# The latents' normalisation of a two-layer transformer kernel moved ahead of the context attention, and norms respread over two later attentions

## The chip, the cores and the metric

The kernel runs on the 8 cores of one Trainium2 chip, without any exchange between them. Each core computes 1024 context tokens (4 of 32 prompts) and a quarter (256 tokens) of one latent sequence, with all the weights. The metric is the device time in microseconds of the slowest core; lower is better.

## The reference, cut to what matters

```
for layer in (0, 1):                       # both streams share the weights
    m = silu(cond) @ mod_w + mod_b         # 6 parameters per channel: sh1 sc1 g1 sh2 sc2 g2
    h = rms_norm(x, norm_g[0]) * (1 + sc1) + sh1
    mixed = mixer(h)                       # layer 0: conv + differential attention
                                           # layer 1: grouped attention with a sink
    x = x + g1 * rms_norm(mixed, norm_g[1])
    h = rms_norm(x, norm_g[2]) * (1 + sc2) + sh2
    f = (silu(h @ w_gate) * (h @ w_up)) @ w_down
    x = x + g2 * rms_norm(f, norm_g[3])
```

D is 1024, the FFN's hidden size 2816, layer 0 has 4 heads of 2x64, layer 1 has 16 heads of 64 on 4 key heads. In layer 0 the latents attend to all 1024 latents of their sequence and 256 cached tokens; in layer 1 to a band of 128 on either side and the cache.

## The kernel before

**Streams.** Activations lie transposed, channels on partitions, 8 chunks of 128 channels. A core works on three groups of 512 tokens: g = 0 and 1 are the context, g = 2 is the latents' window (its own 256 tokens with 128 on each side). A fourth group, called `xt` and after normalisation `aT`, holds the other 512 latents of the sequence; only layer 0's keys, values and convolution edges need it. `xT` is the residual (fp32), `hT` the normalised input (bf16), `M` a 48 KB scratch in which keys, values, mixer outputs and much else lie one after the other.

**Engines.** Each engine has its own program, written out by hand in the same order of steps. A step waits for named events, and every instruction of an engine waits behind the one ahead of it. Small jobs are generators; `pull(job, n)` puts the next n units of a job between the steps of another one. What sets the order is thus the places of the `pull` calls, which stand alike in the programs of TensorE (PE), ScalarE (ACT) and VectorE (DVE).

**A norm** (`norms`, 22 units): unit 0 makes the root of the sum of the branch's output on ACT; units 1 to 8 scale it and add it to the residual on DVE (`added`, lines 1429 and 1431); 2 to 9 square the new residual on ACT (line 969); 4 to 11 sum the squares over channels with a ones matmul (`sum_part`, line 394); 12 is the second root; 13 to 20 scale on DVE (line 1421), 14 to 21 add the shift on ACT (`shifted`, line 987).

**Weights.** GpSimd's queue loads the weights in the fixed order of `PIECES` into a ring of 12288 elements per partition: three large pieces (4096: `modw`, `w_in`, `w_out`, `w_q`) or six of the FFN's gate/up (2048), eight of its down pieces (1408). A load waits until all pieces that lay where it goes are used. One rule breaks the turn of the ring: the first down piece of an FFN's second half always starts at 0. The 24 `modw` pieces (`mod_piece`, line 414: 32 matmuls of 2 columns) give the parameters m, 12 for each layer; pieces 10 and 11 of a layer give g2, which only the norm after the FFN reads.

**Stages that the change touches**, in order:

- *Layer 0's projections*: q, k, v of the context. Meanwhile `xe` (the window) is loaded, squared, summed during the k projection, and scaled and shifted during the v projection.
- *Context attention of layer 0*, 16 iterations (`p0_scores`, `p0_exp`, `p0_out`, `heads_apart`, `head_root`, `heads_normed`, `turned`), with the convolution (`p0_conv`) and 8 `mod` pieces between. `xt` is loaded here, into the half of M from which the values were stored, and normalised by `prenorm2`, one unit in each of iterations 5 to 15.
- *Latents' attention of layer 0*, 80 steps u (`s0_scores`, `s0_out`, `s0_taps`), between which the two contexts' norms (`both`, 44 units, 2 of them ahead) go one unit a step, so all in the first 42 steps, and the 12 mod pieces of layer 1 at the steps of `S0_MODS`.
- *Layer 0's FFN*: contexts first; the latents' part is a job `fs` (`ffn_window`, 60 units and a tail), half of which is pulled beside the norms after the contexts' FFN.
- *Layer 1's attentions*, `attn1(0)`, `attn1(1)` (32 iterations each) and `attn_s1` (the latents, 16). In `attn1(0)` the last 30 units of `fs` go in iterations 0 to 21, and then ten units of the latents' norm `ns`; in `attn1(1)` the first 12 iterations take the rest of `ns` and the output projection `out_a`, the others the latents' projections `ps` (`proj1`, 14 units); `attn_s1` takes `out_b` and the norm `na` two units at a time.

In `ps` a unit projects q or k into a PSUM bank, ACT copies it (`swap_in`), PE multiplies the copy by a permutation into a second bank (`swap`), and DVE combines both (`roped`: lines 1537, 1541, 1543). A bank is named free only by the DVE operation that reads it. Banks come from a pool in turn:

```python
pa, pb, ps = proj1(0, (0, 1, 2, 3, 4, 5)), proj1(1, (0, 1, 2, 3, 4, 5)), proj1(2, (5, 6, 7))
```

In the context attention `turned` and the mod pieces share bank 6, and `prenorm2` has bank 7:

```python
if i % 2 == 1:
    mod_piece(0, 4 + i // 2, (6,))
if i >= 2:
    turned(("O", 0, i - 2), (6,))
```

## Time and profile before

| | |
|---|---|
| median of 3 runs | 1344.14 us (lowest 1343.25) |
| the profiled execution | 1345.47 us |
| its span on the slowest core (5) | 1343.9 us |
| spans of the 8 cores | 1329.1 to 1343.9 us |
| mean granted TensorE clock of a core | 0.946 to 0.954 |
| busy on core 5: PE, ACT, DVE | 1175.4, 623.9, 526.1 us |
| matmuls on core 5 | 7570 |

The profiled execution is 1.6 us longer than its slowest core's span and 1.3 us longer than the median. The page's bars show PE at 8 to 9 tenths in most fortieths of the span, and the clock at 9 to 10 tenths but for a few places; so TensorE is the engine to watch, and the question of each stage is what keeps it waiting or slow there.

### The profile page before, as it was taken

The page shows a single profiled execution, that of the slowest core. Times are in us where ns is not written, and L with a number is a line of the kernel's source. Part 1 is how long each engine was busy: PE and PEld are TensorE (multiplying, and loading weights), DVE is VectorE, ACT ScalarE, POOL GpSimd, SP SyncE. Part 2 cuts the span into 40 slices and gives each one's busy share as a digit, 9 for nine tenths or more (in the row PEclk, how much of TensorE's full clock was granted, in tenths as well). Part 3 has the DMA queues.
Part 4 walks back from the last instruction along what each step waited for, and adds up shares of the span by engine and source line. Part 5 has one row for each costly group of instructions (what it writes and reads, how often), then busy time and mean ns, then how long its engine had stood idle before and what let it go on. Part 6 is the DMA issues. An engine that isn't in the chain of part 4 may idle for free.

```text
span 1343.9 us, 21430 instructions; the slowest of 8 cores (1329.1 to 1343.9 us)
## 1 busy us (share of the span) xinstructions
PE 1175.4 (87%) x7570; PEld 586.7 (44%) x7570; DVE 526.1 (39%) x1088; ACT 623.9 (46%) x1181; POOL 93.5 (7%) x178
## 2 busy tenths in 40 slices
PE   1589867898788999999899999968888799999995
PEld 0234433344444444444344454424445365555543
DVE  1223645752753252012257013356675421012248
ACT  2345566646777643211246459446595512221132
POOL 1000001000000101000111011001000010000000
PEclk9979988999889999999899999969888999999998
DMA  9838968354657544450477677626303054324313
GB/s 176 163 92 173 206 115 145 63 96 82 118 103 140 94 69 68 76 94 11 76 123 123 113 139 130 108 50 109 64 2 63 1 100 71 58 50 73 65 35 133
DMA packets 38008, 126.66 MB, mean 94 GB/s; under 512 B 7696, under 2 KB 10896, under 8 KB 31376
## 3 DMA queue, kind: packets, MB, share of 16 engines
q0 software_dynamic: 27104, 103.43, 46.1%
q1 hardware_dynamic: 10800, 21.85, 4.8%
q8 instruction: 64, 1.05, 0.3%
q14 instruction: 40, 0.33, 0.1%
HBM read 217.16 MB, written 11.53 MB: 170 GB/s over the span
## 4 chain that ended last, share of the span: by engine, by line
PE 72%; DMA 9%; DVE 9%; ACT 6%; issue 5%; DVEq 0%; ACTq 0%; SPq 0%; POOLq 0%
PE ps L399 38%; PE ps L504 14%; PE ps L467 5%; PE ps L405 3%; PE ps L394 2%; DVE s_tdve L1429 2%; DMA s_ring<-modw 2%; PE ps L706 2%; DMA s_m<-xt 2%; DMA s_x<-xp 1%; DVE s_x L1431 1%; PE ps L823 1%; DVE s_tdve L1421 1%; DMA v<-s_m 1%; PE ps L603 1%
## 5 line engine op out<-in xcount | busy, mean ns | idle before, releaser
L399 PE MATMUL ps<-s_h,s_ring 128*128 128x512 bf16 (+1 forms) x2736 | 572.8, 368 | 21.5 <-DMA s_ring<-w_in 9.8
L399 PEld LDWEIGHTS ps<-s_h,s_ring 128*128 128x128 bf16 x2736 | 267.5, 99 | 309.8 <-issue 46.7
L1596 DVE TENSOR_TENSOR s_r<-s_tact,ps 128x512 bf16<-128x512 f32 (+1 forms) x114 | 72.4, 636 | 364.9 <-PE ps L399 336.0
L504 PE MATMUL ps<-s_r,s_ring 128*128 128x512 bf16 (+1 forms) x912 | 188.2, 362 | 4.8 <-DMA s_ring<-w_down 4.1
L1114 ACT ACTIVATE s_tact<-ps 128x512 f32<-128x512 f32 (+1 forms) x132 | 73.8, 560 | 227.4 <-PE ps L399 227.2
L991 ACT ACTIVATE s_m<-ps 128x512 f32<-128x512 f32 (+2 forms) x128 | 70.4, 551 | 142.0 <-PE ps L504 74.4
L504 PEld LDWEIGHTS ps<-s_r,s_ring 128*128 128x128 bf16 x912 | 89.3, 98 | 95.9 <-issue 10.2
L394 PE MATMUL ps<-s_sqr,s_ones 128*128 128x512 bf16 (+1 forms) x200 | 71.0, 393 | 36.3 <-ACT s_sqr L969 35.0
L969 ACT ACTIVATE s_sqr<-s_m 128x512 bf16<-128x512 f32 (+1 forms) x104 | 60.4, 593 | 85.8 <-DVE s_m L1604 65.8
L467 PE MATMUL ps<-s_h,s_ring 128*128 128x512 bf16 (+1 forms) x384 | 86.2, 372 | 2.0 <-ACT s_m L991 1.1
L969 ACT ACTIVATE s_sqr<-s_x 128x512 bf16<-128x512 f32 (+1 forms) x96 | 56.7, 608 | 58.4 <-DVE s_x L1431 39.0
L1429 DVE SCALAR_TENSOR_TENSOR s_tdve<-s_m,s_mpar,s_rstd 128x512 f32<-128x512 f32 (+1 forms) x96 | 67.3, 701 | 35.2 <-ACT s_rstd L980 35.0
L1009 ACT ACTIVATE s_m<-ps 128x512 bf16<-128x512 f32 x112 | 62.8, 597 | 25.2 <-PE ps L693 15.5
L1009 ACT ACTIVATE s_r<-ps 128x512 bf16<-128x512 f32 (+1 forms) x112 | 58.7, 565 | 23.2 <-PE ps L823 21.6
L1421 DVE SCALAR_TENSOR_TENSOR s_tdve<-s_x,s_mpar,s_rstd 128x512 f32<-128x512 f32 (+1 forms) x88 | 60.3, 721 | 20.5 <-ACT s_h L987 14.3
L1943 POOL DMA_DIRECT2D s_ring<-w_gu x66 | 34.9, 530 | 473.7 <-PE ps L399 198.1
L1431 DVE TENSOR_TENSOR s_x<-s_x,s_tdve 128x512 f32<-128x512 f32 (+1 forms) x96 | 62.2, 647 | 10.0
L987 ACT ACTIVATE s_h<-s_tdve,s_mpar 128x512 bf16<-128x512 f32 (+1 forms) x88 | 60.2, 700 | 9.5 <-DVE s_tdve L1421 9.2
L467 PEld LDWEIGHTS ps<-s_h,s_ring 128*128 128x128 bf16 x384 | 37.4, 101 | 43.2 <-issue 8.4
L1604 DVE TENSOR_TENSOR s_m<-s_m,ps 128x512 f32<-128x512 f32 (+1 forms) x48 | 30.7, 642 | 64.2 <-PE ps L504 62.0
L414 PE MATMUL ps<-s_sc,s_ring 128*128 128x2 bf16 x768 | 22.9, 164 | 33.9 <-ACT s_sc L1145 14.6
L394 PEld LDWEIGHTS ps<-s_sqr,s_ones 128*128 128x128 bf16 x200 | 19.4, 99 | 67.3 <-issue 53.1
(129 smaller groups left out, 1052.1 us busy)
## 6 DMA issues: line engine op xcount, KB each, us to landing
s_ring<-w_gu POOLq DMA_DIRECT2D x66, 512.0 KB, 6.5
s_ring<-modw POOLq DMA_DIRECT2D x24, 1024.0 KB, 10.6
s_ring<-w_down POOLq DMA_DIRECT2D x48, 352.0 KB, 5.4
s_ring<-w_in POOLq DMA_DIRECT2D x10, 1024.0 KB, 9.9
s_ring<-w_out POOLq DMA_DIRECT2D x8, 1024.0 KB, 9.3
s_x<-xp SPq DMA_DIRECT2D x2, 2048.0 KB, 22.2
s_ring<-w_q POOLq DMA_DIRECT2D x4, 1024.0 KB, 10.2
yT<-s_x SPq DMA_DIRECT2D x16, 256.0 KB, 2.0
```

The costliest lines, as they stand in the source:

```text
L394: e.matmul(bk[:, 0:W], ones_t[:, :], SQ[(key, "sq", c)][:, 0:W], start=c == 0, stop=c == 7).then_inc(*PE_DONE.mark(*ev))
L399: m = e.matmul(out, wv[:, k, c0:c0 + 128], h[:, k, s0:s0 + W], start=k == 0, stop=k == 7)
L467: m = e.matmul(bk[:, 0:W], wv[:, k, (c % 4) * 128:(c % 4 + 1) * 128], hT[:, g, k, 0:W], start=k == 0, stop=k == 7)
L504: m = e.matmul(bk[:, 0:W], wv[:, j, :], hid(l, j, g, W), start=j == 0, stop=j == JH - 1)
L969: e.activation(out=buf[:, 0:W], in_=src, func=AF.Square, bias=0.0, scale=1.0).then_inc(*ACT_DONE.mark((key, "sq", c)))
L991: e.activation(out=out, in_=src, func=AF.Copy, bias=0.0, scale=1.0).then_inc(*ACT_DONE.mark(*marks, ("free", ev)))
L1009: e.activation(out=p[:, 0:W], in_=PS[key][:, 0:W], func=AF.Exp, bias=0.0, scale=0.125).then_inc(*ACT_DONE.mark(pkey, ("free", key)))
L1114: e.activation(out=t[:, 0:W], in_=PS[key][:, 0:W], func=AF.Silu, bias=0.0, scale=1.0).then_inc(*ACT_DONE.mark(key + ("silu",), ("free", key)))
L1421: e.scalar_tensor_tensor(t[:, 0:W], x, par(l, n, c, g), RS[(key, "rstd")][:, 0:W], ALU.mult, ALU.mult).then_inc(*DVE_DONE.mark((key, "t", ...
L1429: e.scalar_tensor_tensor(t[:, 0:W], M[:, g, c, 0:W], par(l, 2 if kind == "m" else 5, c, g), RS[(key, "rstd")][:, 0:W], ALU.mult, ALU.mult) ...
L1431: e.tensor_tensor(xT[:, g, c, x0:x0 + W], xT[:, g, c, x0:x0 + W], t[:, 0:W], ALU.add).then_inc(*DVE_DONE.mark(("x", key, c), ("free", (key ...
L1596: e.tensor_tensor(hid(l, j, g, W), TA[ks][:, 0:W], PS[ku][:, 0:W], ALU.mult).then_inc(*DVE_DONE.mark(("hid", l, g, j), ("free", ku), ("fre ...
```

## The change

1. `xt` is loaded right behind `xe`, into M[:, 2], which is free then (the small table `lam` moves to M[:, 1]). Both latent groups are normalised during the projections: the squares of `xe` go to the sigmoids and q copies, its sums to the q projection, the squares and sums of `xt` to the k projection. The scaling and the shift of both are done on DVE (`latent_rows`), between the copies of the keys; ACT's 16 shifts go away. The first exponential of the context attention now waits for all of it, as the probabilities lie over `xt`. `prenorm2` is gone from the attention, `turned` has bank 7 for its own, and the rope tables are loaded where `xt` was.
2. In the latents' attention of layer 0 the 44 norm units are spread over 76 of the 80 steps (`S0_NORMS`), 10 mod pieces over all of them, and the shifts of both norms go from ACT to DVE (`SHIFT_DVE`).
3. The pieces 10 and 11 of `modw` for layer 1 are loaded and used in layer 1's FFN, after hidden blocks 12 and 16 (`LATE_MODS`); this also moves every piece between in the ring.
4. `fs` goes one unit per iteration through all of `attn1(0)`; `ns` goes wholly into the first 15 iterations of `attn1(1)`, with `out_a`; in the other 17 `na` has a unit in each odd one and `ps` 14 units, on banks 5 and 7 only, since `na`'s sums hold bank 6; `attn_s1` takes one unit of `na`, no longer two.

```diff
@@ constants, plan
+    LATE_MODS = (12, 16)
...
-            plan_gu(l, max(j0, half * JH), half * JH + JH, 0)
+            for j in range(max(j0, half * JH), half * JH + JH):
+                plan_gu(l, j, j + 1, 0)
+                if l == 1 and j in LATE_MODS:
+                    plan_mod(1, 10 + LATE_MODS.index(j), 11 + LATE_MODS.index(j))
...
-    plan_mod(1, 0, 12)
+    plan_mod(1, 0, 10)
...
-    S0_MODS = (2, 5, 12, 22, 25, 32, 42, 45, 52, 62, 65, 72)
+    SHIFT_DVE = (("b", 0, 0), ("b", 0, 1))
+    S0_MODS = (2, 9, 17, 24, 32, 39, 47, 54, 62, 69)
+    S0_UNITS = 80
+    S0_NORMS = [((u + 1) * 2 * NORM_UNITS) // (S0_UNITS - 4) - (u * 2 * NORM_UNITS) // (S0_UNITS - 4) for u in range(S0_UNITS)]
@@ PE
-        heads0(2, "q", 1)
-        heads0(3, "k", 0, ("a", 0, 2))
+        heads0(2, "q", 1, ("a", 0, 2))
+        heads0(3, "k", 0, "aT", 1)
+        for k in (6, 7):
+            sum_part("aT", k, 512, ALL)
...
-            pull(pre_t, 1 if i >= 5 else 0)
             if i % 2 == 1:
                 mod_piece(0, 4 + i // 2, (6,))
             if i >= 2:
-                turned(("O", 0, i - 2), (6,))
+                turned(("O", 0, i - 2), (7,))
...
-            pull(both, 1)
+            pull(both, S0_NORMS[u])
...
-        ... ps = ... proj1(2, (5, 6, 7))
+        ... ps = ... proj1(2, (5, 7))
...
         for i, _ in enumerate(attn1(0)):
-            if i < 22:
-                pull(fs, 1 if i % 3 else 2)
-            else:
-                pull(fs, 1 if i == 22 else 0)
-                pull(ns, 1)
+            pull(fs, 1)
...
         for i, _ in enumerate(attn1(1)):
-            if i < 12:
-                pull(ns, 1)
+            if i < 15:
+                pull(ns, 1 if i % 2 else 2)
                 pull(out_a, 1)
             else:
-                pull(na, 1 if i == 12 else 0)
-                pull(ps, 1 if i % 3 else 0)
+                pull(na, 1 if i % 2 else 0)
+                pull(ps, 0 if i % 5 == 4 else 1)
...
             pull(out_b, 1)
-            pull(na, 2)
+            pull(na, 1)
...
+            if j in LATE_MODS:
+                mod_piece(1, 10 + LATE_MODS.index(j), (6,))
@@ ACT
+                for k in (2 * c, 2 * c + 1) if g == 0 else ():
+                    square("aT", k, 512, xtt(k), ("xin", 3))
+                if g == 0 and c == 0:
+                    rms_root(("a", 0, 2), 512)
                 if g == 1 and c == 0:
-                    rms_root(("a", 0, 2), 512)
+                    rms_root("aT", 512)
...
-                shifted(("a", 0, 2), 0, 0, 2, 4 * g + t, 512, hT[:, 2])
...
+        w.wait_ge(*ready(("aT", "h", 7)))
         p0_exp(0)
@@ DVE
+        def latent_rows(key, x, h, c0):
+            for c in (c0, c0 + 1):
+                scaled(key, 0, 1, 2, c, 512, x(c))
+            for c in (c0, c0 + 1):
+                w.wait_ge(*ready((key, "t", c)))
+                e.tensor_scalar(h[:, c, :], TD[(key, "t", c)], par(0, 0, c, 2), None, ALU.add)
...
-        for g in range(2):
-            for c in range(4):
-                keep(("k", 0, g, c), kP[g][:, c, :], M[:, g, c, :])
+        w.wait_ge(*ready(("xin", 2)))
+        for c in range(4):
+            latent_rows(("a", 0, 2), lambda k: xT[:, 2, k, :], hT[:, 2], 2 * c)
+            keep(("k", 0, 0, c), kP[0][:, c, :], M[:, 0, c, :])
+        w.wait_ge(*ready(("xin", 3)))
+        for c in range(4):
+            latent_rows("aT", xtt, hTT, 2 * c)
+            keep(("k", 0, 1, c), kP[1][:, c, :], M[:, 1, c, :])
@@ SP
         x_in(2, xT[:, 2, :, :], xe_d)
+        x_in(3, M[:, 2, :, :], xt_d)
...
-        for g in range(2):
-            e.dma_start(out=M[:, g, 4:8, :], in_=xt_d[:, g * 2048:(g + 1) * 2048]...)
-        w.wait_ge(*ready(("aT", "t", 7)))
         for i in range(4):
             e.dma_start(out=rope0[i // 2][i % 2], in_=rope_d[i])
```

The pull calls of ACT and DVE change as those of PE.

## Rows read from the trace of the kernel before

**Rows 1.** Stages, start:end, length; PE PEld DVE ACT POOL busy; clock, DMA, GB/s.

```profile
138.00:222.60 84.60, 59.78 (x982) 33.61 (x980) 50.92 (x151) 53.59 (x165) 7.13 (x13) 0.91 0.76 142
325.50:386.00 60.50, 47.32 (x521) 26.15 (x520) 47.27 (x86) 46.02 (x100) 3.17 (x6) 0.88 0.66 119
386.00:426.60 40.60, 37.85 (x498) 22.91 (x494) 16.39 (x46) 29.16 (x74) 3.69 (x7) 0.97 0.79 134
797.00:870.00 73.00, 71.59 (x422) 33.82 (x423) 23.02 (x59) 52.48 (x65) 8.71 (x17) 1.00 0.74 130
870.00:892.00 22.00, 11.00 (x81) 4.94 (x80) 17.28 (x42) 10.78 (x19) 0.26 (x1) 0.65 0.47 98
892.00:917.30 25.30, 23.21 (x130) 10.15 (x126) 6.71 (x17) 16.49 (x31) 0.73 (x2) 0.90 0.28 53
917.30:962.00 44.70, 34.29 (x292) 21.06 (x292) 29.35 (x88) 22.08 (x43) 5.18 (x9) 0.92 0.56 93
962.00:1015.00 53.00, 41.98 (x354) 23.34 (x353) 39.91 (x96) 42.79 (x88) 0.53 (x1) 0.82 0.06 11
```

**Rows 2.** The latents' loads: issues on SP's queue, ACT's wait, time to landing.

```profile
72.48 0.33 SPq L1950 DMA_DIRECT2D s_x<-xe  x1
151.40 0.91 SPq L1982 DMA_DIRECT2D s_m<-xt  x2
...
174.97 1.15 ACT L969 ACTIVATE s_sqr<-s_m 128x512 bf16<-128x512 f32 x2 [13.03 <-DMA s_m<-xt]
...
s_x<-xe SPq DMA_DIRECT2D x1, 2048.0 KB, 8.8
```

**Rows 3.** DVE's timeline, first operation of iterations 0, 5 and 15, context attention.

```profile
143.51 0.40 DVE L1494 RECIPROCAL s_den<-ps 128x2 f32<-128x2 f32 x2 [3.21 <-PE ps L618]
...
163.37 0.40 DVE L1494 RECIPROCAL s_den<-ps 128x2 f32<-128x2 f32 x2 [0.39 <-PE ps L618]
...
220.55 0.27 DVE L1494 RECIPROCAL s_den<-ps 128x2 f32<-128x2 f32 x2 [0.17 <-DVE s_ob L1510]
```

**Rows 4.** PE's timeline: slow matmuls after a wait, and a run at full clock.

```profile
222.67 6.25 PE L405 MATMUL ps<-s_ring,s_h 128*128 128x512 bf16 x16 [3.00 <-ACT s_m L1036]
...
645.84 9.96 PE L504 MATMUL ps<-s_r,s_ring 128*128 128x512 bf16 x33 [4.14 <-DMA s_ring<-w_down]
...
669.23 7.29 PE L504 MATMUL ps<-s_r,s_ring 128*128 128x512 bf16 x33
```

**Rows 5.** Timelines of ACT (a root's table load) and DVE (two shifts).

```profile
120.13 1.28 ACT L976 ACT_TABLE_LOAD   x1
121.42 0.60 ACT L976 ACTIVATE s_tact<-ps 128x512 f32<-128x512 f32 x1
...
40.25 0.88 DVE L1644 TENSOR_SCALAR s_h<-s_m,s_mpar 128x512 bf16<-128x512 f32 x2
```

**Rows 6.** Groups of instructions in the latents' attention of layer 0 (325 to 426).

```profile
L987 ACT ACTIVATE s_h<-s_tdve,s_mpar 128x512 bf16<-128x512 f32 x16 | 11.9, 742 | 0.8 <-DVE s_tdve L1421 0.8
L414 PE MATMUL ps<-s_sc,s_ring 128*128 128x2 bf16 x384 | 11.4, 163 | 0.0
```

**Rows 7.** DVE's and PE's timeline in layer 1's attentions: an addition, and projection units.

```profile
877.34 0.75 DVE L1429 SCALAR_TENSOR_TENSOR s_tdve<-s_m,s_mpar,s_rstd 128x512 f32<-128x512 f32 x1
878.20 0.69 DVE L1431 TENSOR_TENSOR s_x<-s_x,s_tdve 128x512 f32<-128x512 f32 x1
...
938.12 1.05 PE L399 MATMUL ps<-s_h,s_ring 128*128 128x256 bf16 x8
...
944.33 0.41 DVE L1537 TENSOR_TENSOR s_tdve<-ps,s_m 128x256 f32<-128x256 f32 x1
945.37 0.42 DVE L1541 TENSOR_TENSOR s_tdve<-ps,s_m 128x256 f32<-128x256 f32 x1 [0.63 <-PE ps L431]
...
946.24 0.42 DVE L1531 CAST s_h<-ps 128x256 bf16<-128x256 f32 x1
...
947.45 0.68 DVE L1537 TENSOR_TENSOR s_tdve<-ps,s_m 128x512 f32<-128x512 f32 x1
```

More of the change, by code:

```diff
@@ L442, in ln_sums @@
                     yield
-        def prenorm2(key):
-            for u in range(11):
-                if 1 <= u <= 4:
-                    for c in (2 * u - 2, 2 * u - 1):
-                        sum_part(key, c, 512, (7,))
-                yield
         def norms(post, pre, g, W, pool):
@@ L554, in glu0, with heads0 @@
                     sum_part(sums, k, 512, ALL)
-        def heads0(n, what, g, sums=None):
+        def heads0(n, what, g, sums=None, back=0):
             wv = piece(("in", 0, n), 512)
@@ L560, in heads0 @@
                 h_proj(bk, (what, 0, g, c), wv, c * 128, ("a", 0, g), hT[:, g], 0, 512, *([("used", ("in", 0, n))] if c == 3 and g == 1 else []))
-                for k in (2 * c, 2 * c + 1) if sums else ():
+                for k in (2 * (c - back), 2 * (c - back) + 1) if sums and c >= back else ():
                     sum_part(sums, k, 512, ALL)
@@ L1061, in ln_silu @@
                 yield
-        def prenorm2(key, g, x, ev, h):
-            for u in range(11):
-                if u < 4:
-                    for c in (2 * u, 2 * u + 1):
-                        square(key, c, 512, x(c), ev)
-                if u == 5:
-                    rms_root(key, 512)
-                if u >= 7:
-                    for c in (2 * u - 14, 2 * u - 13):
-                        shifted(key, 0, 0, g, c, 512, h)
-                yield
         def norms(post, pre, g, W):
@@ L1084, in norms @@
                     rms_root(pre, W)
-                if 14 <= u <= 21:
+                if 14 <= u <= 21 and pre not in SHIFT_DVE:
                     shifted(pre, l, 0 if kind == "a" else 3, g, u - 14, W, hT[:, g])
@@ L1438, in mod_end @@
         def mod_end(l, part):
-            w.wait_ge(*ready(("mraw", l, 3 if part == 0 else 11)))
+            w.wait_ge(*ready(("mraw", l, (3, 9, 11)[part])))
             m3 = mpar[l][:, :].rearrange("p (n c i) -> p n c i", n=6, c=8, i=2)
@@ L1698, in dve_program @@
         mod_end(0, 1)
+        mod_end(0, 2)
         heads_normed(("O", 0, 15))
```

88 lines of the change are left out of this document (37 added, 51 removed).

## Prediction

> **What bounds the kernel now.** I read the bars of the page first: PE is busy at 8 to 9 tenths nearly everywhere, so a stage is worth looking at only where PE's tenths or its clock fall. Then the stages by windows [rows 1], to see in each of them how much of its length is PE's work and how far the other engines are from full; then the timelines of PE, DVE and ACT at the places where PE waits. The reader is to see four things. (a) In the context attention of layer 0 PE works 59.8 of 84.6 us, and ACT waits 13.0 us for `xt` in one piece [rows 1, 2]. (b) In the latents' attention the first half takes 60.5 us and the second 40.6 for equally many steps; DVE has 47.3 us of work in the first and 16.4 in the second, ACT 46.0 and 29.2 [rows 1]: the norms lie all in the first. (c) At 645.84 PE waits 4.14 us for a down piece, and the 33 matmuls behind take 9.96 us where 33 others take 7.29 [rows 4]. (d) From 870 to 1015, in layer 1's attentions, PE works 110 of 145 us at a mean clock of 0.65 to 0.92 [rows 1]. The FFNs and projections are PE's own length, and the change leaves them alone.
>
> **Part 1, the early latents.** Iteration 0 of the context attention is at 143.51, iteration 5 at 163.37, 15 at 220.55 [rows 3]. Before the load is waited for, an iteration takes 19.86 / 5 = 3.97 us; afterwards, with `prenorm2` between, (57.2 - 13.0) / 10 = 4.4 us. After the change there is no load to wait for, no `prenorm2`, and `turned` no longer waits for the mod piece's bank; I take 3.9. What is added lies in front: a root of ACT with its table load now falls among the k projections, and its 1.28 + 2 x 0.60 = 2.5 us [rows 5] may hold up PE, as sums of squares stand right behind the projections (0 to 2.5; I take all). DVE gets 8 scalings more (0.75, from row 877.34 [rows 7]) and 16 shifts at 0.44 [rows 5], 13 us; ACT loses 16 shifts of 0.74 [rows 6], 12 us. The new wait, ACT's first exponential behind all of DVE's latent rows, has behind it all of ACT's queue and so PE's `p0_out`. DVE's work of 13 us has the k and v projections as its cover (some 28 us in which PE doesn't need DVE), so I cost it at 0; if the cover were gone it would cost up to 6. The load itself: `xe` goes out at 72.48 and lands 8.8 us later; `xt` took 174.97 - 151.40 = 23.6 us beside weights, so even then it is there at 105 [rows 2], before the k projections. So iteration 15 would come at 143.5 + 2.5 + 15 x 3.9 = 204.5 instead of 220.55: 16 us. Behind it PE starts at half clock today, 16 matmuls in 6.25 us where 0.22 each would be 3.5 [rows 4]; I count 2 of these 2.7. **18 us off.** Bounds: all iterations at 4.4 give 8; at 3.5 (PE's own work) with the clock 25. SP's queue loses a wait of `xt`, and the rope tables come earlier: nothing waits for them.
>
> The Trainium skill (ScalarE: Activation LUTs, What ACT_TABLE_LOAD costs) charges a switch with the load and a drain, about 2.66 us in all. In the trace the load takes 1.28 and the next activation starts 1.29 after it began [rows 5]. By the page the front would cost 3.9 and not 2.5, and the forecast would be 1.4 later; I go by the row.
>
> **Part 2, the spread norms.** The stage is 60.5 + 40.6 = 101.1 us [rows 1]. PE's work in it is 47.3 + 37.9 = 85.2; two mod pieces of 11.4 / 12 = 0.95 leave it [rows 6]; a mean clock of 0.88 and 0.97 [rows 1] means that 14.5 + 2.4 = 17 us were at half clock, which cost up to 8.5, I take 6.5. So 76.8 us are left at full clock. DVE: 63.7 + 16 x 0.44 = 70.7. ACT: 75.2 - 11.9 = 63.3 [rows 1, 6]. No engine has more than PE, but all come near. In the second half PE is busy 0.93 of the time, with the others half idle; in the first half 0.78, with both at 0.77. Spread, DVE is at 0.81 of 87. I take 0.88, between the ends and nearer to the second half, since the units are now 1.7 steps apart and a square, a sum and an addition no longer wait for one another: 76.8 / 0.88 = 87. **14 us off**, bounds 0.93 and 0.78: 18 to 3.
>
> **Part 3, the two late mod pieces.** Their 1.9 us come back in layer 1's FFN, where PE waits for nothing: **1.9 on**. The ring shifts by two large pieces, that is by a third of a turn. In layer 0's FFN the first down piece of the second half, forced to place 0, lies today over gate/up block 20, and the next over 21, so the queue can't load the second before the last block is used. Counted through the new order, the first lies over block 18, the second over 19, the third and fourth over 20. PE then has four down pieces, 9 us of work, while the others land: the 4.14 us wait and the 2.7 us of slow clock behind it go [rows 4]. **6.8 off**; nothing if the wait only moves to the fifth piece. In layer 1's FFN every load keeps three or more blocks of lead.
>
> **Part 4, layer 1's attentions.** Four pieces [rows 1]. `attn1(0)` is 73.0 + 22.0 = 95 us. In its last ten iterations only 11.0 us of PE's work at a clock of 0.65 is done, 0.7 us each at full clock; DVE's 17.3 us hold them up. With one unit of `fs` each the same PE work fills it: 73 + 7 + 2 for the last turns = 82, **13 off**. The first part of `attn1(1)`, 25.3 us, gets three iterations and ten units of `ns` more: PE 23.2 + 2, ACT 16.5 + 8, DVE 6.7 + 11.5 + 3 [rows 1, 7]; 30 us, **4.7 on** (2 to 12). The second part, 44.7 us: a unit of `ps` takes DVE 946.24 - 944.33 = 1.91 us today, of which 0.63 waits for PE's swap, and the heads 947.45 - 946.24 = 1.21 in each odd iteration [rows 7]; this chain is the stage. With banks 5 and 7 the projections all fall on bank 7 and the swaps on 5. So a projection waits until DVE's first operation has freed the one before, and the swap stands behind the projection: DVE's gap grows by a projection, 0.9 (1.05 with its tail [rows 7]), twice that for the two k units: 8 x 0.9 + 2 x 1.8 = 10.8. Eight additions of `na` at 1.44 stand ahead of the unit in DVE's queue, 11.5. Three iterations leave, -2.1. 44.7 + 10.8 + 11.5 - 2.1 = 65: **20 on**. Bounds: 45, if additions and projections fill DVE's 15 idle us, and 80, if PE also falls to its lower clock. `attn_s1`, 53.0: ACT loses a root and seven squares, 42.8 to 37, DVE 11.5 of 39.9; at ACT's share of today, 0.81, that is 46: **7 off** (4 to 12). Part 4 in all: 13 - 4.7 - 20 + 7, **5 on**.
>
> **Sum.** -18 - 14 + 1.9 - 6.8 + 5 = -31.9. The profiled execution took 1345.5, so 1313.6; it stood 1.3 above the median: **1312**.
>
> **The rivals.**
> - *The two banks cost little.* If DVE's additions fill the gaps that the projections leave, the second part of `attn1(1)` takes 48 and not 65: 1295. For it: DVE is idle 15 of 44.7 us. Against: its order is fixed, the addition stands before the operation that frees the bank.
> - *Spreading gives back little.* All three engines near full wait for one another: the latents' attention at 0.78 takes 98, the context's iteration 4.4: 11 and 10 us of the gain are gone, 1333. For it: today's first half. Against: there the norms have one unit each step.
> - *The latents are not early.* If the second 2 MB holds up the weights of the k projection, what part 1 gains is paid in front: 1330. Against: 23.6 us at the loaded rate still end before 105 [rows 2].
> - *Slower: the lower clock takes the latents' attention.* Its work is spread so that PE has a short gap at every scores and output matmul; the stage's clock is already 0.88 in the first half [rows 1]. With all its 76.8 us of work at 1.2 GHz it takes 154 in place of 87: 1379. It decides from 32 / 76.8, 42% of the stage's matmul work at the lower level; below that the kernel is still faster than before. Against: 17 of 101 us are low today, right after longer waits. The Trainium skill (TensorE: Matmul & The Clock Gate, A second HAM failure mode: psum-queue depth-cycling) describes this case: going through PSUM banks each iteration with frequent micro-idles makes the clock go back and forth between its two levels.
>
> **How the numbers follow.** Forecast 0.45 (its own range 1300 to 1323), two banks cheap 0.20, little from spreading 0.22, latents not early 0.05, lower clock 0.04, something else 0.04. Two per cent, about what a measurement of this kernel can tell from no change, is 27 us: 1317 and 1371. Seven tenths of the forecast and nearly all of the first rival lie below 1317: faster 0.58; slower only by the last: 0.03; same 0.39. The range reaches from the first rival's inner side with part 1 at its bound, 1288, to the second, 1334.
>
> **What would show it.** The context attention: no wait of ACT for `xt`, iterations of 3.9 us, the stage 66 us long. The latents' attention: 87 us, periods of ten steps all alike, DVE and ACT at 0.7 to 0.8. No DMA wait at the second half's first down pieces. `attn1(0)` 82 us; in `attn1(1)` PE's projections of `ps` waiting for DVE's line of the cosine product, 65 us; `attn_s1` 46. I am wrong if part 4 as a whole gains, if the ring's wait only moves, or if the clock falls in stages that were at 1.0.

## The result and the profile after

The changed kernel takes 1348.55 us (median of 6 runs, 1347.54 to 1349.65) against 1344.74 for the kernel before in the same session; the ratio is 1.0033, 95% interval 1.0020 to 1.0046. It is no faster, by this interval a little slower, and 36.5 us above the forecast of 1312, outside its range. The profiled execution took 1349.6 us (span 1347.9, core 4); before it was 1345.5 (span 1343.9). In some executions the cores of one die, or of both, had a lower clock and the time was 2 to 14% longer; every ratio in this document leaves those out.

The two timelines of PE were cut at the same instructions, on core 5 before and core 4 after. All lengths in us:

```
stage, from / to the first matmul of        before   after   change   forecast
start / scores of context attention, layer 0 138.3   142.3     +4.0   } -18
context attention / latents' v               84.3     70.6    -13.7   }
latents' projections / out projection        66.7     71.1     +4.4      0
out projection / latents' attention          36.4     38.3     +1.9      0
latents' attention / its last sums          101.4    101.7     +0.3    -14
layer 0's FFN, layer 1's projections        369.4    360.4     -9.0     -6.8
attn1(0) / out projection of layer 1         97.6     83.2    -14.4    -13
attn1(1) / latents' projection               28.4     34.5     +6.1     +4.7
latents' projection / attn_s1                39.4     64.4    +25.0    +20
attn_s1 / FFN of layer 1                     64.8     63.0     -1.9     -7
FFN of layer 1 to the end of the span       317.1    318.4     +1.3     +1.9
sum                                                            +4.0    -31.9
```

These cuts lie some us beside those of [rows 1], so a forecast is put to the row that holds most of its stage; the forecast's sum has part 4's +4.7 rounded to +5. The table is of one core each. Over the eight cores of the same two executions the means move alike: the front +4.2, the context attention -12.9, the latents' attention -0.4, the stretch with layer 0's FFN -5.7, the second part of `attn1(1)` +24.1. The second part takes 38.0 to 40.9 us on the cores before and 62.2 to 64.7 after.

First by windows of the changed kernel, core 4, for the stages that moved: window, its length, then busy us and instructions of PE, weight loads, DVE, ACT and POOL, granted clock, DMA share, GB/s.

```profile
142.30:212.90 70.60, 58.30 (x974) 32.69 (x974) 46.96 (x145) 44.49 (x151) 7.51 (x13) 0.90 0.79 149
212.90:284.00 71.10, 59.54 (x320) 26.57 (x321) 45.12 (x84) 36.68 (x61) 2.65 (x5) 0.96 0.55 94
284.00:322.30 38.30, 34.69 (x153) 14.58 (x154) 0.67 (x1) 20.80 (x37) 1.06 (x2) 0.94 0.28 42
322.30:424.00 101.70, 85.07 (x949) 48.05 (x947) 69.45 (x146) 65.72 (x156) 5.82 (x11) 0.90 0.63 113
784.40:867.60 83.20, 78.80 (x504) 37.63 (x504) 29.66 (x85) 58.27 (x76) 8.98 (x17) 1.00 0.71 122
867.60:902.10 34.50, 28.26 (x181) 13.14 (x180) 22.52 (x49) 26.96 (x50) 4.30 (x7) 0.91 0.68 123
902.10:966.50 64.40, 42.88 (x246) 24.40 (x245) 34.45 (x86) 20.15 (x40) 2.14 (x4) 0.62 0.24 42
966.50:1029.50 63.00, 54.07 (x428) 32.40 (x427) 35.89 (x89) 45.48 (x98) 1.05 (x2) 0.78 0.09 15
```

The reader is to see the clock column: `attn1(0)`, which ended at 0.65 before [rows 1], is at 1.00 throughout, and the seventh row, the second part of `attn1(1)`, is at 0.62, the lowest of the stages.

The context attention answers to [rows 3]. PE's timeline of the changed kernel (start, duration, engine, line, operation, in brackets the idle time before it and its releaser): the two waits among the k projections, then two of the three iterations that meet a new diagonal's turn, then the end of the stage.

```profile
116.77 0.90 PE L401 MATMUL ps<-s_sqr,s_ones 128*128 128x512 bf16 x2 [1.53 <-ACT s_sqr L967]
120.75 0.89 PE L401 MATMUL ps<-s_sqr,s_ones 128*128 128x512 bf16 x2 [0.93 <-ACT s_sqr L967]
...
176.80 0.65 PE L620 MATMUL ps<-s_r,s_m 128*128 128x129 bf16 x8 [1.16 <-DVE s_m L1495]
178.50 3.12 PE L605 MATMUL ps<-s_r,s_diag 64*64 64x512 bf16 x32 [1.05 <-DVE s_m L1476]
...
194.00 0.65 PE L620 MATMUL ps<-s_r,s_m 128*128 128x129 bf16 x8 [1.17 <-DVE s_m L1495]
195.69 3.23 PE L605 MATMUL ps<-s_r,s_diag 64*64 64x512 bf16 x32 [1.05 <-DVE s_m L1476]
...
212.88 0.38 PE L412 MATMUL ps<-s_ring,s_h 128*128 128x512 bf16 x1 [4.04 <-DVE s_m L1476]
```

From 178.50 to 195.69 four iterations take 17.2 us, 4.3 each: every fourth one has two waits for DVE (2.2 us together), and behind them a convolution of 3.1 us in place of 1.9, part of it at the lower clock. In the kernel before four iterations take 17.8 us, 4.5 each, from 186.53 to 204.37. PE waits for DVE there too, at the end of the stretch:

```profile
202.67 0.65 PE L618 MATMUL ps<-s_r,s_m 128*128 128x129 bf16 x8 [2.05 <-DVE s_m L1502]
204.37 3.47 PE L603 MATMUL ps<-s_r,s_diag 64*64 64x512 bf16 x32 [1.05 <-DVE s_m L1483]
```

The attention became 13.7 us shorter and the wait for `xt` was 13.0 [rows 2]: the load went, and the iterations became little shorter.

Next, what the forecast had at nothing. PE's timeline at layer 0's out projection:

```profile
278.47 0.38 PE L429 MATMUL ps<-s_m,s_permb 128*128 128x512 bf16 x1 [0.62 <-ACT s_m L1001]
284.02 2.29 PE L467 MATMUL ps<-s_h,s_ring 128*128 128x512 bf16 x5 [5.17 <-DVE s_tdve L1534]
```

L1534 is DVE's product of the rotated q with the sine, which reads the last swap. Before, the same matmul started without a wait. The same 24 matmuls take 7.44 us from here and 5.34 before.

In the latents' attention the shortened list of the mod pieces (L421) in PE's timeline; the third, sixth and seventh lie on steps 17, 39 and 47:

```profile
345.94 0.97 PE L421 MATMUL ps<-s_sc,s_ring 128*128 128x2 bf16 x32 [1.99 <-ACT s_h L1025]
354.38 0.95 PE L421 MATMUL ps<-s_sc,s_ring 128*128 128x2 bf16 x32
...
374.26 0.94 PE L421 MATMUL ps<-s_sc,s_ring 128*128 128x2 bf16 x32 [0.61 <-ACT s_h L1025]
386.19 0.94 PE L421 MATMUL ps<-s_sc,s_ring 128*128 128x2 bf16 x32 [1.83 <-ACT s_h L1025]
```

L1025 is ACT's read of the transposed head before, in bank 6, the bank of the mod pieces. No mod piece waited for it before.

At the second half's down pieces, which answer to the 4.14 us in [rows 4], PE runs on:

```profile
634.74 0.81 PE L406 MATMUL ps<-s_h,s_ring 128*128 128x512 bf16 x3
635.39 9.66 PE L504 MATMUL ps<-s_r,s_ring 128*128 128x512 bf16 x44
```

And the stage that costs 25 us. First PE, then DVE, for the same two units of the latents' projection in `attn1(1)`; L406 is the projection (bank 7), L429 the swap (bank 5), L1530 the cosine product that frees bank 7, L1534 the sine product that reads the swap. They answer to [rows 7].

```profile
919.82 1.87 PE L406 MATMUL ps<-s_h,s_ring 128*128 128x256 bf16 x8 [3.11 <-DVE s_tdve L1530]
921.48 0.42 PE L429 MATMUL ps<-s_r,s_permb 128*128 128x256 bf16 x1
921.69 0.43 PE L839 MATMUL ps<-s_r 128*128 128x65 bf16 x4
922.05 0.60 PE L823 MATMUL ps<-s_r 64*128 64x256 bf16 x2
924.90 1.86 PE L406 MATMUL ps<-s_h,s_ring 128*128 128x256 bf16 x8 [2.25 <-DVE s_tdve L1530]
926.56 0.42 PE L429 MATMUL ps<-s_m,s_permb 128*128 128x256 bf16 x1
```

```profile
919.26 0.41 DVE L1530 TENSOR_TENSOR s_tdve<-ps,s_m 128x256 f32<-128x256 f32 x1
922.00 0.42 DVE L1534 TENSOR_TENSOR s_tdve<-ps,s_m 128x256 f32<-128x256 f32 x1 [2.33 <-PE ps L429]
922.53 0.43 DVE L1536 TENSOR_TENSOR s_m<-s_tdve 128x256 bf16<-128x256 f32 x1
922.88 0.75 DVE L1421 SCALAR_TENSOR_TENSOR s_tdve<-s_m,s_mpar,s_rstd 128x512 f32<-128x512 f32 x1
923.73 0.69 DVE L1423 TENSOR_TENSOR s_x<-s_x,s_tdve 128x512 f32<-128x512 f32 x1
924.34 0.42 DVE L1530 TENSOR_TENSOR s_tdve<-ps,s_m 128x256 f32<-128x256 f32 x1
```

Read from 919.26: DVE's cosine product frees the bank, PE's projection follows and then the swap, DVE waits 2.33 us and goes on with the sine product, then the addition (L1421, L1423), then the next cosine product at 924.34. The unit takes 5.08 us, and in it PE and DVE wait for each other in turn.

### The profile page after: what moved, and what is told of

It is laid out like the page before. It is cut to its first block, busy times and chain, and to the rows that moved or that the text cites. A ratio compares the mean times of both kernels' runs of the same rounds, so it can differ in the third digit from the quotient of the medians.

```text
span 1347.9 us, 21405 instructions; the slowest of 8 cores (1341.1 to 1347.9 us)
## 1 busy us (share of the span) xinstructions
PE 1186.3 (88%) x7570; PEld 592.1 (44%) x7570; DVE 538.8 (40%) x1120; ACT 603.9 (45%) x1149; POOL 94.6 (7%) x178
## 3 DMA queue, kind: packets, MB, share of 16 engines
q8 instruction: 64, 1.05, 0.3%
## 4 chain that ended last, share of the span: by engine, by line
PE 76%; DVE 8%; DMA 6%; ACT 5%; issue 5%; DVEq 0%; ACTq 0%; SPq 0%; POOLq 0%
PE ps L406 39%; PE ps L504 15%; PE ps L467 6%; PE ps L412 3%; PE ps L401 2%; PE ps L706 2%; DMA s_ring<-modw 2%; PE ps L605 1%; DVE s_tdve L1421 1%; DMA s_x<-xp 1%; PE ps L823 1%; PE ps L725 1%; PE ps L421 1%; DMA s_gnt<-gn 1%; PE ps L693 1%
## 5 line engine op out<-in xcount | busy, mean ns | idle before, releaser
L406 PE MATMUL ps<-s_h,s_ring 128*128 128x512 bf16 (+1 forms) x2736 | 583.1, 372 | 37.3 <-DVE s_tdve L1530 17.9
L406 PEld LDWEIGHTS ps<-s_h,s_ring 128*128 128x128 bf16 x2736 | 269.6, 100 | 330.7 <-issue 67.7
L504 PE MATMUL ps<-s_r,s_ring 128*128 128x512 bf16 (+1 forms) x912 | 185.4, 359 | 0.5 <-DVE s_m L1585 0.5
L467 PE MATMUL ps<-s_h,s_ring 128*128 128x512 bf16 (+1 forms) x384 | 88.4, 379 | 7.1 <-DVE s_tdve L1534 5.2
L1421 DVE SCALAR_TENSOR_TENSOR s_tdve<-s_m,s_mpar,s_rstd 128x512 f32<-128x512 f32 (+1 forms) x96 | 67.3, 701 | 43.2 <-ACT s_rstd L978 43.2
L1423 DVE TENSOR_TENSOR s_x<-s_x,s_tdve 128x512 f32<-128x512 f32 (+1 forms) x96 | 62.2, 648 | 10.0
L421 PE MATMUL ps<-s_sc,s_ring 128*128 128x2 bf16 x768 | 23.0, 164 | 38.3 <-DMA s_ring<-modw 17.6
L985 ACT ACTIVATE s_h<-s_tdve,s_mpar 128x512 bf16<-128x512 f32 (+1 forms) x64 | 42.8, 689 | 9.1 <-DVE s_tdve L1405 9.0
L725 PE MATMUL ps<-s_r,s_m 128*128 128x129 bf16 x320 | 33.4, 232 | 9.2 <-DVE s_m L1495 7.0
## 6 DMA issues: line engine op xcount, KB each, us to landing
s_ring<-w_in POOLq DMA_DIRECT2D x10, 1024.0 KB, 10.8
```

The lines of the kernel that those rows point to most:

```text
L406: m = e.matmul(out, wv[:, k, c0:c0 + 128], h[:, k, s0:s0 + W], start=k == 0, stop=k == 7)
L467: m = e.matmul(bk[:, 0:W], wv[:, k, (c % 4) * 128:(c % 4 + 1) * 128], hT[:, g, k, 0:W], start=k == 0, stop=k == 7)
L504: m = e.matmul(bk[:, 0:W], wv[:, j, :], hid(l, j, g, W), start=j == 0, stop=j == JH - 1)
L1421: e.scalar_tensor_tensor(t[:, 0:W], M[:, g, c, 0:W], par(l, 2 if kind == "m" else 5, c, g), RS[(key, "rstd")][:, 0:W], ALU.mult, ALU.mult) ...
L1423: e.tensor_tensor(xT[:, g, c, x0:x0 + W], xT[:, g, c, x0:x0 + W], t[:, 0:W], ALU.add).then_inc(*DVE_DONE.mark(("x", key, c), ("free", (key ...
```

## The experiments

There are twelve kernels, each compared with the kernel before by a ratio; 0.001 of it is 1.3 us. The changed kernel is at 1.0033. A stage's length below is that of one core of the profiled execution, where no range is given.

### Banks and additions in attn1(1)

**e1_third_bank**, in all three engines' programs:

```
-  proj1(2, (5, 7))
+  proj1(2, (5, 6, 7))
-      pull(na, 1 if i % 2 else 0)        # second part of attn1(1)
+      pull(na, 1 if i == 15 else 0)
-      pull(na, 1)                        # attn_s1
+      pull(na, 2)
```

> The changed kernel with the second part of attn1(1) as before: the latents' projection on banks 5, 6 and 7 again, one unit of the first latents-free norm there instead of eight, and two of its units per iteration in the latents' attention of layer 1. Everything else as changed. In the trace of the changed kernel the second part takes 78 us in place of 44.7. Theory A (the two-bank chain with its projections at the lower clock, and the additions ahead of it, are what was lost): the second part comes back to 43 us (three iterations fewer than before), the latents' attention of layer 1 takes 3.5 us more: 1348.5 - 35 + 3.5 = 1317. Rival B (DVE's total work in both stages is the bound, so it only moves): 78 falls to 60 and the latents' attention rises to 60: 1341.

Measured 1329.87 us, ratio 0.9882 (0.9864 to 0.9900): 20 us under the changed kernel. The profiled core's second part took 38.3 us and `attn_s1` 66.1. Theory A's 1317 was 13 us too low and rival B's 1341 was 11 too high. The part came back even below A's 43; what was wrong is the 78 us that the expectation starts from, a stretch that is longer than this part (64.4 us between the cuts of the table). From 64.4 the part gives back 26.1 and `attn_s1` takes 3.1.

**e2_two_banks**, the same with the banks as changed:

```
-  proj1(2, (5, 6, 7))
+  proj1(2, (5, 7))
```

> As e1_third_bank, but with the projection still on banks 5 and 7 alone: it tells the banks from the additions. Theory A: a projection waits for DVE's cosine product and DVE's sine product for the swap behind the projection; in the trace of the changed kernel that gap is 2.33 us of DVE per unit and 4.04 for the k units, PE being at the lower clock. Eight units of 2.33 and two of 4.04, 26.7 us, stay, against 0.63 each before; only the seven additions of 1.44 us, 10, go, and 3.5 come back: about 1342. Rival B (the additions are what makes the chain long; without them the gaps are filled by heads): as e1_third_bank, 1317 to 1322.

Measured 1345.55 us, ratio 0.9993 (0.9983 to 1.0003). The second part took 52.9 us. So the third bank is worth 14.6 us there, the additions 64.4 - 52.9 = 11.5, which is eight times 1.44, of which 3.5 come back in `attn_s1`. By the ratios the bank is worth 0.0111, 14.9 us, of the whole kernel and the additions 0.0040, 5.4 us; by the means over eight cores they are 10.5 us in the part, of which 3.7 come back. The expected 1342 was 2 to 4 us low. The windows of the second part, of e1_third_bank and then of e2_two_banks:

```profile
905.30:943.60 38.30, 30.07 (x240) 19.00 (x240) 23.60 (x70) 16.58 (x33) 2.14 (x4) 0.88 0.39 71
```

```profile
904.40:957.33 52.93, 38.25 (x241) 22.98 (x241) 23.81 (x70) 16.68 (x33) 2.14 (x4) 0.67 0.29 52
```

The same 240 matmuls keep PE busy for 30.07 us at a clock of 0.88 and for 38.25 at 0.67: 8.2 of the 14.6 us are PE at the lower of its two levels for longer, 6.4 are more waiting.

**e9_third_bank_adds** (on e7_combined, below) puts the eight additions back, with three banks; PE's and ACT's units of that norm stay behind:

```
   # DVE, attn1(1), second part; PE and ACT: i in (15, 17, 19, 21)
-      pull(na, 1 if i == 15 else 0)
+      pull(na, 1 if i % 2 else 0)
   # DVE, attn_s1
-      pull(na, 2)
+      pull(na, 1 if i < 4 else 2)
```

> e7_combined with the change's eight additions of the first norm back in the second part of attn1(1), one per odd iteration on DVE, while the projection keeps its three banks (PE's sums and ACT's squares of that norm follow in the latents' attention of layer 1, since bank 6 is taken). It is the rival of the prediction put by itself: do the additions fill the gaps of DVE? In e7_combined this part takes 38.0 us, DVE 23.6 of it. Theory A (with three banks they fill DVE's 14 idle us): the part takes 38 to 41, the latents' attention 64 in place of 66: 1317 to 1319. Theory B (they stand in the chain of swaps with their whole 1.44 us, as the prediction had it and as two banks showed: 64.4 against 52.9 in e2_two_banks): the part takes 48, 2 come back behind it: 1325.

Measured ratio 0.9846 (0.9827 to 0.9865), 1325 us by it, against 0.9790 for e7_combined: 7.5 us slower. The part took 48.8 us:

```profile
889.90:938.70 48.80, 36.97 (x242) 21.62 (x242) 34.40 (x86) 17.59 (x35) 2.14 (x4) 0.74 0.32 56
```

Theory B's 48 and 1325 came out. DVE has 14 idle us of 38 in this part, and additions of 11.5 us do not go into them. PE's nearly equal matmuls (242 for 240) are busy for 36.97 us in place of 30.07 in e1_third_bank, at a clock of 0.74 in place of 0.88, so the lower clock is in these 10.8 us too; how much is the additions' own time and how much the clock's is not separated. The DVE timeline shows where the idle time lies (this kernel's lines are one further down, so L1531 is the cosine product):

```profile
900.40 0.41 DVE L1531 TENSOR_TENSOR s_tdve<-ps,s_m 128x256 f32<-128x256 f32 x1
901.45 0.42 DVE L1535 TENSOR_TENSOR s_tdve<-ps,s_m 128x256 f32<-128x256 f32 x1 [0.63 <-PE ps L429]
901.98 0.42 DVE L1537 TENSOR_TENSOR s_m<-s_tdve 128x256 bf16<-128x256 f32 x1
902.32 0.74 DVE L1422 SCALAR_TENSOR_TENSOR s_tdve<-s_m,s_mpar,s_rstd 128x512 f32<-128x512 f32 x1
903.17 0.69 DVE L1424 TENSOR_TENSOR s_x<-s_x,s_tdve 128x512 f32<-128x512 f32 x1
```

The gap is between the cosine product and the sine product (L1535); the addition stands outside of it, ahead of the next unit.

### The bank of layer 0's out projection

**e3_out_bank**:

```
-  out_a, out_b = mixed_out(0, 0, (0,1,2,3,4,5), (7,)), mixed_out(0, 1, (0,1,2,3,4,5), (6,))
+  out_a, out_b = mixed_out(0, 0, (1,2,3,4,5,0,1,0), (7,)), mixed_out(0, 1, (2,3,4,5,0,1,2,3), (6,))
+  turn[(0, 1, 2, 3, 4, 5)] = 15
```

> The changed kernel with one thing different: layer 0's out projection starts on bank 1 and not on bank 0. Moving the sum of squares of xt among the k projections takes one turn more of the eight banks, so all later ones are shifted by one, and bank 0, where the out projection starts, is that of the last swap of q. In the changed kernel PE waits 5.17 us there for the last rope's product, and the next 24 matmuls take 7.44 us in place of 5.20. Theory A (it is this bank alone): 4.3 + 2.0 us come back: 1342. Rival B (the out projection waits for the last ropes anyway, by the sums' banks or by ACT's copies): no change, 1348.

Measured 1343.42 us, ratio 0.9986 (0.9976 to 0.9996), 6.3 us under the changed kernel, as theory A had it. The latents' projections took 65.8 us (71.1), the out projection up to the attention 36.2 (38.3). The loss was this bank alone. By the program, one sum of squares more in the rotation of all eight banks moves every later allocation by one; that stands some 170 us ahead of the place where it was paid for.

### The latents' attention: norms and mod pieces

Four kernels make a square: norms spread or in the first 42 steps, mod pieces on every seventh or eighth step or on the old ones. With the norms' places goes the engine that adds their shifts, DVE or ACT, so "spreading" below is both together; no run separates them.

```
   # e4_norms_first
-  SHIFT_DVE = (("b", 0, 0), ("b", 0, 1))
+  SHIFT_DVE = ()
-  S0_NORMS = [((u + 1) * 2 * NORM_UNITS) // (S0_UNITS - 4) - ...]
+  S0_NORMS = [1] * S0_UNITS
   # e5_mods_25
-  S0_MODS = (2, 9, 17, 24, 32, 39, 47, 54, 62, 69)
+  S0_MODS = (2, 5, 12, 22, 25, 32, 42, 45, 52, 62)
   # e6_first_mods: both edits
```

**e4_norms_first.** 

> The changed kernel with the latents' attention's norms as before: one unit in each of the first 42 steps, ACT adding the shifts; the ten mod pieces stay where the change put them. Theory A (spreading gave nothing, since each head's turn still waits for DVE's and ACT's units; the stage took 103.5 us before and 104.0 after): within 3 us of the changed kernel, 1346 to 1351. Rival B (spreading does gain and something else ate it): 1358 or more. Rival C (spreading itself costs, by gaps at every turn of a head and the clock): 1340.

Measured 1357.92 us, ratio 1.0091 (1.0075 to 1.0107), stage 107.1 us. That is rival B at its edge, and A and C fell: spreading gains 5.4 us of this stage, and something else eats part of the gain. The mod pieces on steps 17, 39 and 47 wait here even longer:

```profile
352.68 0.99 PE L421 MATMUL ps<-s_sc,s_ring 128*128 128x2 bf16 x32 [3.91 <-ACT s_h L1025]
...
385.41 0.99 PE L421 MATMUL ps<-s_sc,s_ring 128*128 128x2 bf16 x32 [1.83 <-ACT s_h L1025]
397.17 0.94 PE L421 MATMUL ps<-s_sc,s_ring 128*128 128x2 bf16 x32 [1.24 <-ACT s_h L1025]
```

**e5_mods_25.** 

> The changed kernel with the latents' attention's ten mod pieces on the old steps (2 or 5 behind each head's first step, so 2, 5, 12, 22, 25, 32, 42, 45, 52, 62) in place of every seventh or eighth step. In e4_norms_first PE waits 3.91, 1.83 and 1.24 us at a mod piece for ACT to read the transposes of the head before, in the changed kernel 1.99, 0.61 and 1.83; both use bank 6, and the transposes are issued at the sixth step behind a head's first. In the kernel before no mod piece waits. Theory A (this bank is what kept the spread norms from paying): the 4.4 us and about 1 of slow clock go: the stage 96.5 us in place of 101.7, 5 us off the changed kernel, 1346. Rival B (PE waits there for DVE and ACT anyway): within 1.5 us of the changed kernel.

Measured 1343.41 us, ratio 0.9988 (0.9978 to 0.9998), 6 us under the changed kernel, where theory A had 5; the stage takes 94.8 to 95.5 us on the eight cores, and no mod piece waits on any of them.

**e6_first_mods.** 

> As e5_mods_25, but with the norms one unit in each of the first 42 steps and ACT adding the shifts, as before: the fourth corner of the square with the changed kernel, e4_norms_first (107.1 us of stage) and e5_mods_25. Theory A (mods and norms add up): the 7 us of e4's waits at mod pieces go, the stage takes 100 us (before it took 101.4 with two mod pieces more), so 7 us under e4_norms_first, and spreading is worth 3.5 us with the mods at the old steps. Rival B (spreading is worth nothing once the mods are right): e5 and e6 the same within 1 us. Rival C: spreading is worth the 14 us that the prediction gave it: e6 at 110 us of stage.

Measured 1356.25 us, ratio 1.0075 (1.0056 to 1.0093), stage 104.3 us. All three numbers failed, A's 3.5 us for spreading as well as B's 0 and C's 14. The mod pieces' 7 us of waiting went, and the stage became only 2.8 shorter. PE's waits for squares and exponentials, and a lower clock, stand in their place. The windows of the stage, of e6_first_mods and then e5_mods_25:

```profile
324.70:429.00 104.30, 88.11 (x949) 48.76 (x947) 63.67 (x131) 75.56 (x172) 5.82 (x11) 0.87 0.61 110
```

```profile
316.60:411.50 94.90, 82.00 (x949) 46.87 (x947) 69.34 (x147) 65.43 (x156) 5.81 (x11) 0.95 0.74 121
```

With the mod pieces placed well, spreading is worth 9.4 us of this stage (11.7 by the ratios; the rest is not accounted for), with them placed badly 5.4. The same 949 matmuls take 6.1 us less PE time, since the clock is 0.95 and not 0.87.

**e8_clear_turns** (on e5_mods_25) keeps the norms away from the turn of a head:

```
-  S0_NORMS = [((u + 1) * 2 * NORM_UNITS) // (S0_UNITS - 4) - ...]
+  S0_NORMS = [1 if 1 <= u % 10 <= 6 else 0 for u in range(S0_UNITS)]
```

> As e5_mods_25, and the norms' 42 units lie on steps 1 to 6 of each head, none on steps 7 to 9 and 0. In the changed kernel PE waits four times, 1.45, 3.02, 1.07 and 1.41 us, at a head's first output matmul for DVE to have read the head before; DVE's order has a norm unit ahead of it there. Theory A (that unit is the wait): about 5 us of the 7 go, the stage takes 92 us, 1341. Rival B (DVE is late by its whole work, denser in steps 1 to 6 now): as e5_mods_25 within 1.5 us, or slower.

Measured 1350.09 us, ratio 1.0033 (1.0022 to 1.0045), stage 102.7 us: 7.8 us longer than e5_mods_25. Theory A fell. PE waits for ACT's exponentials up to 2.69 us in the steps that now all hold a norm unit, and still three times for DVE to have read the head before (0.82, 0.72 and 1.29 us): thinning them out was worth more than keeping the turn clear.

### The repairs together, and the parts by themselves

**e7_combined**: the edits of e1_third_bank, e3_out_bank and e5_mods_25.

> The changed kernel with the three repairs together: the second part of attn1(1) as in e1_third_bank, layer 0's out projection on bank 1 as in e3_out_bank, the mod pieces as in e5_mods_25. If the three are independent: -20.5, -7 and -5 from the changed kernel's level (1.0033 of the kernel before): 1.0033 x 1346 - 32.5 = 1318, a ratio of 0.979. Rival (the gains meet the same later wait): 1324 or more.

Measured 1317.66 us, ratio 0.9790 (0.9772 to 0.9807): the three losses were independent; the ratios of the single repairs add up to 0.0243, and so does this one. It is 28 us faster than the kernel before, where the forecast had 32.

**e10_late_latents** takes part 1 out of it (the diff's lines on `prenorm2`, `latent_rows`, `heads0`, `turned`'s bank and `xt`'s load, reversed, and layer 0's out projection on bank 0 as before).

> e7_combined without part 1 of the change: xt comes in pieces behind the stores, the norm of its rows lies in the context attention of layer 0 as before, the out projection starts on bank 0 with the phase it had before. What part 1 is worth by itself once its bank is mended. Theory A (by the stages: the context attention 84 in place of 70.6, the front 5.5 shorter): 8 us longer, 1326. Theory B (the prediction's 18 us, if the other stages had hidden some of it): 1336. Theory C (the front grows as much as the attention falls): 1318 to 1320.

Measured 1324.77 us, ratio 0.9839 (0.9822 to 0.9856): part 1 is worth 6.6 us, near theory A's 8. The context attention is back at 80 to 84 us, the front is shorter by some 5.

**e11_no_late_mods** takes part 3 out of it:

```
-  plan_mod(1, 0, 10)                    +  plan_mod(1, 0, 12)
-  if l == 1 and j in LATE_MODS: plan_mod(...)
-  S0_MODS = (2, 5, ..., 62)             +  S0_MODS = (2, 5, ..., 62, 65, 72)
```

> e7_combined without part 3: all twelve mod pieces of layer 1 planned and used in the latents' attention (steps 62, 65 and 72 too), so that the ring of weights has the phase it had before. Theory A (the phase is what made PE wait at layer 0's second half of down pieces): the wait of some 4 us and its slow clock come back, 8.6 us in the FFN; 1.9 move from layer 1's FFN to the latents' attention: 8 us longer, 1326. Theory B (the wait went because other things come earlier): 1318. Theory C (the prediction's size, 6.8): 1324.

Measured 1321.31 us, ratio 0.9814 (0.9791 to 0.9836): 3.2 us slower, where 8 were expected. The wait of PE for a down piece is back, in its old place and size:

```profile
629.09 10.08 PE L500 MATMUL ps<-s_r,s_ring 128*128 128x512 bf16 x33 [4.03 <-DMA s_ring<-w_down]
```

The stretch from there to `attn1(0)` took 151.5 to 158.0 us on the eight cores, 147.3 to 149.1 in e7_combined. The wait is there on every core, of 2.5 to 4.4 us; before it was 2.6 to 4.8, and the slowest core, whose trace the prediction read, had 4.1. Theory A names the cause; its size was that of one core.

This kernel also has the norms spread over the same twelve mod pieces on the same steps as the kernel before. Its latents' attention takes 95.6 to 97.2 us on the eight cores, before 101.3 to 105.4: against the kernel before, spreading gave 4.3 us on the slowest cores (97.1 for 101.4) and 6.0 by the means, and not the 9.4 of the square.

**e12_sums_later** (on e7_combined) puts the sums of `xt`'s squares one projection later:

```
-  heads0(3, "k", 0, "aT", 1)
-  for k in (6, 7): sum_part("aT", k, 512, ALL)
-  heads0(3, "k", 1)
+  heads0(3, "k", 0, "aT", 2)
+  heads0(3, "k", 1, "aT", -2)
```

> e7_combined with the sums of xt's squares one projection later: those of rows 0 to 3 behind the third and fourth k projection of the first half, 4 to 7 behind the first and second of the other half. In the changed kernel PE waits 1.53 and 0.93 us there for ACT's squares. Theory A (only ACT's lag): these 2.5 us go, 1315. Theory B (DVE's latent rows come later by it and hold up ACT's first exponential and the first scores): no change or up to 3 us slower.

Measured 1311.98 us, ratio 0.9742 (0.9719 to 0.9766), the fastest of all, 6 us under e7_combined where 2.5 were expected. The two waits are gone from the front; the intervals of the two (0.9772 to 0.9807 against 0.9719 to 0.9766) do not overlap. Theory B fell. In the profiled execution the slowest core's front is 139.8 us, in e7_combined's 144.8. Half of that is the 2.46 us; the rest lies earlier, at a wait for a weight piece of layer 0's projections, e7_combined's first:

```profile
73.64 9.79 PE L406 MATMUL ps<-s_h,s_ring 128*128 128x512 bf16 x31 [5.43 <-DMA s_ring<-w_in]
```

```profile
73.22 8.75 PE L406 MATMUL ps<-s_h,s_ring 128*128 128x512 bf16 x32 [3.36 <-DMA s_ring<-w_in]
```

This wait is 1.9 to 5.4 us over the cores in e7_combined and 1.8 to 5.1 in e12_sums_later, and this experiment does not touch it. Whether it gave the other 3 us in every run, or only in the two that were profiled, is open.

## Why the prediction was wrong

The forecast summed to -31.9, the stages to +4.0. By its own steps:

**Part 1, forecast -18, measured -9.7, and +6.3 behind it.** The missing load was right: 13.0 us of wait went. The step that failed is the iteration at 3.9 us. It was the mean of the first five. Over a full turn of four an iteration takes 4.3 us after the change and 4.5 before, as PE waits for DVE in one of the four in both. The prediction's bound of 4.4 for all iterations, 8 us of gain, was near what came (9.7). In the front 2.5 us were forecast for ACT and are there (1.53 + 0.93), but the eight sums that moved out of the attention into the front, 1.7 us, were not counted. The front grew by 4.0 us. Its clock is 0.89 where it was 0.95, and a wait for a weight piece in it is 1.9 to 4.9 us over the cores, so these terms account for it only roughly. Costed at nothing, and wrong: the bank. I had followed the queues that the moved steps pass, not the rotation of banks that they take a turn of; that cost 4.4 + 1.9 us, and e3_out_bank gives it back. "The latents are not early" was not the case: ACT squares the first rows of `xt` at 111.85 without a wait. The new wait of ACT's first exponential, costed at 0, did not show: ACT starts it at 142.95 without a wait, right behind its last copy of v.

**Part 2, forecast -14, measured +0.3.** Two errors. The first, some 6.8 us, is the step that took two mod pieces out of the stage and said nothing of the other ten: they moved too, three of them behind the transposes in bank 6, and e5_mods_25 shows the price. The second is the size of what spreading gives: with the mod pieces right the stage is 94.9 us, not 87. PE's share came out as assumed (82.0 / 94.9 = 0.86 against 0.88), but it is a share of 82.0 us of work at a clock of 0.95, not of 76.8 at full clock. The forecast took 6.5 us off PE's work for the clock; with the two mod pieces gone 83.3 were left, and 82.0 is 1.3 less. The rival "spreading gives back little" had the direction right: against the kernel before spreading gave 4 to 6 us (e11_no_late_mods), in the square 9.4, and nowhere the 12 that are left of the 14 without the two mod pieces.

**Part 3, forecast 1.9 - 6.8, measured +1.3 and -9.0** on the profiled cores; e11_no_late_mods gives 3.2 us in all against 4.9. The counting of the ring was right: the wait went and came back with the phase. That it only moves, to the fifth piece, was not the case. The -9.0 is that of the two cores read; by the means over eight cores the stretch is 5.7 us shorter.

**Part 4, forecast +5, measured +14.8.** `attn1(0)` was right (-13, measured -14.4), with its clock at 1.00. In `attn1(1)` the mechanism was right, two banks making a chain of DVE's cosine product, PE's projection, the swap, DVE's sine product, and the additions standing outside of its gaps: 8 x 1.44 = 11.5 forecast, 11.5 measured in this part between e2_two_banks and the changed kernel, 10.8 with three banks. That the two agree so closely is partly luck, since the clock fell with the additions. The term that was mis-sized is the projection in the chain: 0.9 us each at full clock, while in this chain the clock is at 0.62, so that a projection takes 1.87 and DVE's gap is 2.33. The banks were forecast at 10.8 us and cost 14.6. The rest of the miss is the first part (+6.1 for +4.7) and `attn_s1`, which gave 1.9 and not 7: it was taken to shrink with ACT's work, 42.8 to 37 us, but it lost 10 us of DVE work and 4 of ACT's and hardly moved, so neither sets its length. What does was not found.

**The rivals.** "The two banks cost little" is refuted by e2_two_banks for the banks and by e9_third_bank_adds for the additions. The lower clock did decide one stage, but in `attn1(1)` and not where the rival had it. The Trainium skill (TensorE: Matmul & The Clock Gate, A second HAM failure mode: psum-queue depth-cycling) tells of frequent micro-idles between matmul groups that take turns at PSUM banks, with the clock going to and fro. By that rule the trace agrees for this stage: 0.62 in the changed kernel and 0.67 in e2_two_banks, 0.88 with the third bank. In the changed kernel the clock is 0.69 to 0.87 up to 921.4, the lower level throughout from there to 960.1, and 0.95 behind it. "The latents' attention wholly at the lower clock" did not come: it is at 0.90. Of the prediction's signs of being wrong one came: layer 0's out projection, at 1.00 before, is at 0.94 behind the new wait.

The range failed because its width came from the bounds of the costs that were named. Two of the losses, 6.3 us at a bank and 6.8 at another, had no term at all, and both are of one kind. The chances have a slip too: seven tenths of 0.45 and all of 0.20 make 0.52 for faster, and the text has 0.58. That e12_sums_later stands at 1311.98, the forecast's number, bears nothing out: it holds four repairs that the forecast did not have, and its stages are other than forecast.

**Open** are why e6_first_mods, with two mod pieces fewer, takes 104.3 us where the kernel before takes 101.4 (PE waits 16 us in both, so all of it is the clock, 0.87 where it was 0.92, and what lowered it is not shown); what sets the length of `attn_s1`; what spreading is worth without the shifts' move to DVE; and the 3 us more of e12_sums_later.

## What to carry to other kernels

When an instruction moves, follow the buffers that it takes a turn of as closely as the queues that it passes: in a rotation, one allocation more or less can change who waits for whom far behind it, here some 170 us later, and a list of steps that is "spread evenly" can put a matmul right behind the user of its own bank. Idle time of an engine inside a chain of handovers is no room for work: the work must be able to stand inside the gap, in that engine's own order. And where a chain makes the matmul engine wait at every link, cost its matmuls at the lower clock as well, as a bound: with two banks this stage ran at 0.62 and 0.67. Read a wait for a DMA on every core before pricing it.
